# Weight blocks that hold columns of both halves of a gated unit, and taps that begin behind the first group

### What does this kernel compute?

```python
u = h @ w_in
x_m, z, glu_a, glu_b = jnp.split(u, [D_MLSTM, 2 * D_MLSTM, 2 * D_MLSTM + D_CONV], axis=-1)
...
a = glu_a * jax.nn.sigmoid(glu_b)
a = causal_depthwise_conv(a, w_dw, b_dw)              # 31 taps for each of 1024 channels
a = jax.nn.silu(group_layer_norm(a, N_CONV_GROUPS, g_cn, b_cn))
return jnp.concatenate([h_m, a], axis=-1) @ w_out
```

### What was edited?

A weight block of the glu now holds 256 columns of glu_b and 256 of glu_a, so that each of four groups gives two tiles of b and the same two tiles of a. A piece of 512 KB comes by two DMAs, with rows of 1 KB instead of 2 KB. The limit of VectorE's taps rises by two tiles after each group. The other engines follow the same order of groups.

```diff
+def two_ranges(key, srcs):
+
+    parts = [(256 * i, src.rearrange("(k p) n -> p k n", p=P)) for i, src in enumerate(srcs)]
+    return key, [[(col, None, src[:, k:k + 2, :]) for col, src in parts] for k in (0, 2)], True
...
-        for half in range(2):
-            gemm_blocks(f"glu_b{l}{half}", w_in, 0, DT, GLU_B + 512 * half, 1, some(2, rest))
-            gemm_blocks(f"glu_a{l}{half}", w_in, 0, DT, GLU_A + 512 * half, 1, some(2, rest))
+        for pair in range(4):
+            for kh in range(2):
+                plan.append(two_ranges((f"glu{l}{pair}", 0, kh),
+                                       [w_in[512 * kh:512 * kh + 512, col + 256 * pair:col + 256 * pair + 256]
+                                        for col in (GLU_B, GLU_A)]))
+                plan.extend(some(1, rest))
...
                 # TensorE
-                for half in range(2):
-                    gemm(f"glu_b{l}{half}", 0, DT, h, lambda n: ("glu_b", l, 4 * half + n),
-                         lambda n: (glu_gate, (l, 4 * half + n)))
-                    gemm(f"glu_a{l}{half}", 0, DT, h, lambda n: ("glu_a", l, 4 * half + n),
-                         lambda n: (conv_in, (l, 4 * half + n)))
+                for pair in range(4):
+                    gemm(f"glu{l}{pair}", 0, DT, h,
+                         lambda n: ("glu_a", l, 2 * pair + n - 2) if n >= 2 else ("glu_b", l, 2 * pair + n),
+                         lambda n: (conv_in, (l, 2 * pair + n - 2)) if n >= 2 else (glu_gate, (l, 2 * pair + n)))
...
                 # VectorE
-                for half in range(2):
-                    gemm(f"glu_b{l}{half}", 0, DT, None, lambda kh: taps.run(4))
-                    gemm(f"glu_a{l}{half}", 0, DT, lambda n: glu_a(4 * half + n), lambda kh: taps.run(4))
-                    taps.limit = (124, len(VECTOR_TAPS))[half]
+                for pair in range(4):
+                    gemm(f"glu{l}{pair}", 0, DT, lambda n: glu_a(2 * pair + n - 2) if n >= 2 else None,
+                         lambda kh: taps.run(4))
+                    taps.limit = min(2 * CONV_G * (pair + 1), len(VECTOR_TAPS))
...
                     # the queue of loads
-                        dst = raw[s][:, off:off + size].rearrange("p (k n) -> p k n", k=src.shape[1])
+                        if size is None:
+                            dst = raw[s][:, :].rearrange("p (k n) -> p k n", k=2)[:, :, off:off + 256]
+                        else:
+                            dst = raw[s][:, off:off + size].rearrange("p (k n) -> p k n", k=src.shape[1])
```

More of the change, by code:

```diff
@@ L1027, in feed_piece @@
                     t = slot_of[key]
-                    size = sum(part[1] for part in piece)
+                    size = sum(part[1] or PIECE // 2 for part in piece)
                     place = slice(PIECE * n, PIECE * n + size)
@@ L1216, in glu_b @@
                         glu_gate.mark(l, n), 1)
-                for half in range(2):
-                    gemm(f"glu_b{l}{half}", 0, DT, lambda n: glu_b(4 * half + n))
-                    gemm(f"glu_a{l}{half}", 0, DT)
+                for pair in range(4):
+                    gemm(f"glu{l}{pair}", 0, DT, lambda n: glu_b(2 * pair + n) if n < 2 else None)
                 taps.limit = len(POOL_TAPS)
@@ L2164, in layer @@
                 taps = Taps(POOL_TAPS, pool_add)
-                for half in range(2):
-                    gemm(f"glu_b{l}{half}", 0, DT)
-                    gemm(f"glu_a{l}{half}", 0, DT)
+                for pair in range(4):
+                    gemm(f"glu{l}{pair}", 0, DT)
                 taps.limit = len(POOL_TAPS)
```

### What did one profiled run look like?

The page is one execution under the profiler, slowest core; times in us unless marked ns, Lnnn a source line. Parts: engine busy times, 40 slices in busy tenths (PEclk is TensorE's granted clock), DMA queues, the critical chain, the costliest instruction groups (busy, mean ns, idle before and its releaser), DMA issues.

```text
span 2700.1 us, 28656 instructions
## 1 busy us (share of the span) xinstructions
PE 2419.1 (90%) x11181; PEld 1849.9 (69%) x11181; DVE 1003.2 (37%) x1872; ACT 1008.0 (37%) x1651; POOL 1116.0 (41%) x616
## 2 busy tenths in 40 slices
PE   5999679899999989976888999997997898999997
PEld 2777447667777758754666777784786666888886
DVE  1378953131012139996313101114221573203322
ACT  2335464343323233555534332324222563422223
POOL 1347624433343534872353334353432321444443
PEclk6999899899999989988998999997998998999998
DMA  6544301335444333220032343332221211343331
GB/s 210 190 159 145 102 1 34 107 126 182 160 161 152 94 94 91 86 74 0 32 109 94 125 141 110 124 94 86 63 63 54 55 25 32 94 126 102 92 103 47
DMA packets 157974, 265.71 MB, mean 98 GB/s; under 512 B 27792, under 2 KB 35472, under 8 KB 157840
## 3 DMA queue, kind: packets, MB, share of 16 engines
q1 hardware_dynamic: 149488, 249.53, 28.7%
q10 hardware_dynamic: 8352, 14.35, 1.6%
HBM read 255.46 MB, written 8.39 MB: 98 GB/s over the span
## 4 chain that ended last, share of the span: by engine, by line
PE 77%; DVE 11%; ACT 6%; POOL 3%; issue 2%; DMA 1%; SPq 0%; DVEq 0%; ACTq 0%; POOLq 0%
PE bank L562 23%; PE bank L564 22%; PE bank L563 22%; DVE bank L1744 4%; PE bank L532 2%; DVE acc L1770 2%; POOL w_lo L2115 1%; DVE y L1649 1%; PE bank L671 1%; POOL conv_acc L2161 1%; PE bank L852 1%; PE bank L838 1%; DVE x_all L1643 1%; PE bank L690 1%; PE bank L544 1%
## 5 line engine op out<-in xcount | busy, mean ns | idle before, releaser
L2115 POOL TENSOR_TENSOR w_lo<-w_raw,w_hi 128x1024 fp32r<-128x1024 f32 x344 | 814.9, 2391 | 1060.3 <-ACT w_hi L1035 1059.8
L562 PE MATMUL bank<-h_hi,w_lo 128*128 128x512 f32 x1728 | 697.9, 404 | 65.6 <-POOL w_lo L2115 36.8
L563 PE MATMUL bank<-h_lo,w_hi 128*128 128x512 f32 x1728 | 679.9, 393 | 0.0
L564 PE MATMUL bank<-h_hi,w_hi 128*128 128x512 f32 x1728 | 679.9, 393 | 0.0
L1035 ACT ACTIVATE w_hi<-w_raw 128x1024 fp32r<-128x1024 f32 x344 | 341.3, 1040 | 836.4 <-PE bank L564 815.0
L562 PEld LDWEIGHTS bank<-h_hi,w_lo 128*128 128x128 f32 x1728 | 328.1, 190 | 191.2 <-issue 115.0
L564 PEld LDWEIGHTS bank<-h_hi,w_hi 128*128 128x128 f32 x1728 | 328.5, 190 | 71.0
L563 PEld LDWEIGHTS bank<-h_lo,w_hi 128*128 128x128 f32 x1728 | 329.1, 190 | 66.3 <-issue 3.1
L1744 DVE SCALAR_TENSOR_TENSOR bank<-a_pad,params,bank 128x512 f32<-128x512 f32 x406 | 276.0, 749 | 2.1
L562 PE MATMUL bank<-f_hi,w_lo 128*128 128x512 f32 x512 | 203.6, 398 | 7.7 <-DVE columns L1589 7.7
L564 PE MATMUL bank<-f_hi,w_hi 128*128 128x512 f32 x512 | 201.2, 393 | 0.0
(11 more groups left out here) (287 smaller groups left out, 3225.1 us busy)
## 6 DMA issues: line engine op xcount, KB each, us to landing
w_raw<-in_w_in SPq DMA_DIRECT2D x144, 512.0 KB, 3.8
w_raw<-in_w_ff SPq DMA_DIRECT2D x128, 512.0 KB, 4.3
w_raw<-in_w_ada SPq DMA_DIRECT2D x96, 512.0 KB, 4.8
w_raw<-in_w_out SPq DMA_DIRECT2D x32, 512.0 KB, 3.9
w_raw<-in_w_mod SPq DMA_DIRECT2D x24, 512.0 KB, 5.5
x_spill<-x_all ACTq DMA_DIRECT2D x3, 2048.0 KB, 11.2
x_old<-x_spill ACTq DMA_DIRECT2D x2, 2048.0 KB, 9.4
w_raw<-in_w_out_attn SPq DMA_DIRECT2D x8, 512.0 KB, 3.7
```

The costliest lines, as they stand in the source:

```text
L562: pe.e.matmul(ps, w_lo[t][:, c0:c0 + P], hi, start=first, stop=False, skip_group_check=True)
L563: pe.e.matmul(ps, w_hi[t][:, c0:c0 + P], lo, start=False, stop=False, skip_group_check=True)
L564: return pe.e.matmul(ps, w_hi[t][:, c0:c0 + P], hi, start=False, stop=last, skip_group_check=True)
L2115: pool.e.tensor_tensor(w_lo[t][:, place], raw[s][:, 0:size], w_hi[t][:, place].bitcast(F32), ALU.subtract).then_inc(raw_free[s], 1)
```

### How fast was the old version?

| | us |
|---|---|
| median of 3 runs | 2693.65 (2691.94 to 2694.17) |
| the profiled execution: time | 2701.69 |
| the profiled execution: span | 2700.1 |
| TensorE busy, matmuls | 2419.1 (90%) |
| VectorE busy | 1003.2 (37%) |
| ScalarE busy | 1008.0 (37%) |
| GpSimd busy | 1116.0 (41%) |
| taps on VectorE (L1744), x406 into PSUM | 276.0, 749 ns each, 4% of the chain that ended last |

### What was predicted before the run?

TensorE (90% busy) sets the end almost everywhere, except where it waits for VectorE's taps behind q, k, v. Gains of 21.5 us in layer 0 and 19 us in layer 1, together about 40 us, give 2653 us, between 2645 and 2662.

### What happened to the run time?

The kernel now needs 1.0% less time.

The changed kernel took 2664.8 us (median of 4 runs, 2662.7 to 2671.7) beside 2693.8 us for the kernel before: a ratio of 0.9900, 95% interval 0.9888 to 0.9911, or 29 us less by the medians. About 40 us less had been forecast, and the time lies 3 us above the forecast range. The profiled execution of each kernel was slower than the median of the timed ones; between the two profiles, each of one execution, the span fell by 30.0 us (2700.1 to 2670.1).

A forecast was written before the change was run, and what follows sets the result against it.

The forecast's parts named there:

- Taps counted, waits gone: Beside glu groups, x_m, z and q, k, v: 216 taps instead of 184 run there, leaving one of about 0.7 us.
- Short rows and VectorE's fuller glu groups: Glu groups: 32 taps and two gates, 22.4 us against 21.8 of products, fit; DMA share 0.69 leaves room for 1 KB rows.
- short rows that halve the rate of the weights: Rival, glu groups: waits for weights of 30 us in layer 0, 20 in layer 1, about 2703 us; slower 0.02.
- In layer 0 21.5 us, in layer 1 19 us: Behind q, k, v: ScalarE's idle 20.46 us plus about 1 us goes; layer 1 starts 16.9 us earlier, plus the scores.
- what the half clock behind the gap cost the scores: Layer 1, behind the gap: scores of 7.03 us at a low clock no longer stand in the way; 19 us with the 16.9.

### Why the forecast had the direction right and the gain too large

**Main cause.** The gain is 32 taps of the convolution in each of two layers, which VectorE did behind the q, k, v products while TensorE waited 23.29 and 21.04 us for its PSUM banks, and which it now does earlier, with 32 taps beside the second glu group, while TensorE is busy. With the new weight blocks but the taps held back to their old start, the kernel took 2695.3 us (1.0007 of the kernel before), and both waits were there again (23.28 and 21.03 us). With the taps started early it took 2664.8 us.

**Taps counted, waits gone: right.** The forecast counted 216 of 217 taps beside dense products, one left over. One is left (0.75 us), and TensorE's transposes of v in layer 0 start without a wait.

**Short rows and VectorE's fuller glu groups: right that they are free.** The DMA share in the first glu groups is 0.70 after 0.69, TensorE is busy 46.00 of 46.00 us there, and with the taps held back the new blocks alone took 2695.3 us, at most about 4 us above the kernel before (the upper end of the interval). The forecast's rival, short rows that halve the rate of the weights, was priced at 20 us of waiting in layer 1; the rows don't bear that price, since twice a DMA share of 0.32 would still be 0.64.

**"In layer 0 21.5 us, in layer 1 19 us": the step that failed.** The sum took the wait off the end, looked for costs beside the glu groups alone, and put what stands between (z and q, k, v) and what follows (the heads) at nothing. Two terms were missing.

The first is the order of the taps. The one tile without a partner comes last. Each of its taps reads the sum that the tap before has just written, and they follow one another at 0.79 us (29 taps in 22.92 us at the end of the kernel before); taps of two tiles in turn follow at 0.66 us (32 in 21.15 us beside the last z products of the kernel before). Moving all taps forward by 32 brought the slow ones beside the last z and q, k, v products, where TensorE needs VectorE's copies soon. In layer 0 TensorE waited 3.23 us instead of 0.91, the granted clock then fell to 0.50 for 6 us, and the last copy of k came at 315.39 us instead of 310.45. The forget row gained 17.0 us. Both rates could be read from the trace before the change; the second stands in this row of its timeline:

```profile
279.96 21.15 DVE L1744 SCALAR_TENSOR_TENSOR bank<-a_pad,params,bank 128x512 f32<-128x512 f32 x32
```

With the lone tile put first, and the limits set to match, the kernel took 2656.5 us, 8.3 less. About 7 us of that is the order of the taps: from the first glu product to the forget row layer 0 was 4.5 us shorter and layer 1 2.5 us; the rest lies in the heads, one of which was short again. The Trainium skill ("VectorE: DVE Perf Modes", section "The DRAIN you can't avoid") measures a chain of copies with a semaphore after each as no slower than one with a semaphore after the last alone. That is another comparison, which no run here repeats. Here a tap that waits for the one right before it costs 0.13 us more than one that waits for the tap two before. Taps in turn also go to two PSUM banks by turns, and a lone tile's to one; which of the two makes the difference is not shown.

The second is the clock in the heads. The forecast counted only what the half clock behind the gap cost the scores, and took the heads as unchanged. They became longer: from the forget row to the gating of the last head it is 87.3 us instead of 82.6 in layer 0 (329.15 to 416.46, before 346.11 to 428.72) and 88.1 instead of 84.3 in layer 1, because the granted clock fell to 0.50 in the value products of head after head. The mean clock of a head and its length go together in these profiles: heads at 0.92 or 1.00 took 21.2 to 21.9 us, heads at 0.85 or 0.86 took 23.3 to 24.0, both kinds in one execution of the kernel with the lone tile first. With products repeated in the gaps of that stage the clock stayed at 1.00, a head took 21.2 us instead of 23.8, and the kernel took 2659.1 us, 5.7 less, with more work for TensorE. The same repeats in the kernel before gave nothing (1.0001), so this loss is one that the changed kernel has and the kernel before has not. The Trainium skill ("TensorE: Matmul & The Clock Gate", section "HAM oscillation — how this bites in real kernels") describes bursts of products that start at the half clock again after each wait; the trace of the changed kernel agrees, with 0.50 behind the sparse work of heads 1 to 3. In layer 1 of the kernel before, two heads with the same products ran at 1.00 throughout.

With the lone tile first and the products repeated, both, the kernel took 2651.4 us, where 2653 had been forecast. The value of the moved taps was rightly sized: with the lone tile first the forget row came 21.9 us earlier in layer 0 and 17.1 in layer 1, counted from the layer's first glu product, where the forecast had 21.5 and, before what the scores would give, 16.9. These two terms are what was missing.

**What stays open.** Why the clock falls for longer in the heads of the changed kernel is not shown. The products of a head are the same and in the same order; only what stands in front of the heads differs. With the taps held back, one head in layer 0 took 23.3 us although the wait was there, so the old arrangement is no sure guard. One execution of each kernel was profiled, so how much its heads vary from execution to execution is not known either. Also, 6.5 of the 30.0 us between the two profiles lie behind the heads of layer 1, in work that the change doesn't touch; in one stretch of layer 1's MLP the clock is 1.00 after and 0.98 before. So the profiles give the change itself about 24 us, about what the forecast 40 less the two terms (7 us of slow taps and 8.5 us of longer heads) leave; the medians of the timed runs give 29. No run was made for these.

### What carries over to other kernels?

When work is pulled forward out of a wait, the queue behind it moves too: ask which piece of it will now stand at the places that had slack before, and price that piece at its own rate, not at the mean. Here a chain with one accumulator ran slower than two in turn (0.79 us a tap after 0.66); put the odd one where the other engine needs nothing soon. Where sparse products are on the path, read the granted clock in fine windows for every change in front of them; repeating a product in a gap was cheaper here than the half clock behind it (2659.1 us after 2664.8).

### What did the runs show of the hardware?

- VectorE's instructions for these taps (128x512 float32, sum in PSUM) show about 0.75 us each in both orders, but start 0.66 us apart in turns of two tiles (and two banks) and 0.79 us apart on one tile (and one bank).
- More work made TensorE's stage shorter: in heads 1 and 2 of layer 0 75 instructions and 18.48 us busy in 21.00 us at clock 1.00, where the kernel without the repeats needed 23.8 us with stretches at 0.50. In the kernel before, where heads took 21.2 us already, the same repeats brought nothing (1.0001).
